# Gated delta core: the last convolution tap of a value pair moved from the step of the taps to the step of the activation

## The diff under test

The three taps that DVE adds for a pair were all added in the step `taps`. Now taps 1 and 2 are added there, and tap 3 in the next step, `silu`, behind DVE's part of the inverse in that step. Each tap is two instructions, one for each channel block. Nothing else changes: ACT still waits for tap 3 before it applies silu.

```diff
-            def value_taps_dve(self, dve, s):
+            def value_taps_dve(self, dve, s, taps):
                 dve.wait_ge(self.g_tap3, 2 * s + 2)
-                for k in range(1, 4):
+                for k in taps:
                     for c in range(2):
...
             def value_dve(self, dve, B, i):
                 what, v = self.VALUES[B].get(i, ("", 0))
                 if what == "taps":
-                    self.value_taps_dve(dve, v)
+                    self.value_taps_dve(dve, v, (1, 2))
+                elif what == "silu":
+                    self.value_taps_dve(dve, v, (3,))
                 elif what == "back":
                     self.value_back_dve(dve, v)
```

## The computation

```python
def gated_deltanet_mixer(x, w_in, conv_w, a_log, dt_bias, norm_w, w_out):
    proj = x @ w_in
    qkv, z, b, a = jnp.split(proj, ...)
    qkv = jax.nn.silu(causal_depthwise_conv(qkv, conv_w))      # four taps along time
    q, k, v = jnp.split(qkv, [GDN_KEY_DIM, 2 * GDN_KEY_DIM], axis=-1)
    ...
    o = chunk_gated_delta_rule(q, k, v, g, beta)               # needs inv(I + A), chunks of 64
    o = o * lax.rsqrt(mean(o * o) + RMS_EPS) * norm_w
    o = o * jax.nn.silu(z)
    return o @ w_out
```

## Where the time went without the edit

| what | before |
|---|---|
| time, median of 3 | 1651.03 us (1648.91 to 1651.04) |
| profiled execution, its own time | 1647.32 us |
| its span | 1645.6 us |
| PE busy | 1610.9 us (98%) |
| DVE busy | 1010.1 us (61%) |
| ACT busy | 884.4 us (54%) |
| first to last tap of the value pairs (L1454) | 750.7 to 852.6 us |

### One profiled run, no edit

How to read it: one execution, slowest core, us unless ns; L and a number is a source line. 1 busy time by engine, 2 the same in 40 slices (tenths; PEclk the granted TensorE clock), 3 DMA queues, 4 the chain that set the end, 5 groups by cost and what they waited for, 6 DMA issues and landing times.

```text
span 1645.6 us, 25757 instructions
## 1 busy us (share of the span) xinstructions
PE 1610.9 (98%) x10213; PEld 1323.8 (80%) x10213; DVE 1010.1 (61%) x1572; ACT 884.4 (54%) x1376; POOL 133.2 (8%) x152
## 2 busy tenths in 40 slices
PE   8999999999999999999999999999998899999999
PEld 7888888888888888877887878888876687788887
DVE  5555565755556554687676676554666645766673
ACT  6454465645455543785555555443676533466662
POOL 2000001000000000204020010000210000002220
PEclk9999999999999999999999999999999999999999
DMA  8666565666557655542222458655532212456652
GB/s 275 190 181 191 179 205 166 205 184 187 190 165 217 183 187 175 193 152 80 90 79 82 125 167 229 183 189 166 178 120 89 78 31 90 153 175 183 177 181 90
DMA packets 209240, 261.76 MB, mean 159 GB/s; under 512 B 21803, under 2 KB 145122, under 8 KB 209122
## 3 DMA queue, kind: packets, MB, share of 16 engines
q1 hardware_dynamic: 208834, 259.60, 51.4%
q10 hardware_dynamic: 288, 0.52, 0.1%
HBM read 259.01 MB, written 1.05 MB: 158 GB/s over the span
## 4 chain that ended last, share of the span: by engine, by line
PE 86%; DVE 7%; ACT 4%; issue 1%; POOL 1%; DVEq 0%; ACTq 0%
PE acc L459 25%; PE acc L461 24%; PE acc L460 24%; DVE low L434 2%; PE tr L717 1%; ACT high L424 1%; PE aux L1004 1%; PE tr L535 1%; PE tr L3477 1%; DVE gdn_cv L1454 1%; PE aux L1012 1%; PE aux L2728 1%; PE aux L1019 0%; PE acc L3075 0%; DVE gdn_kf L1385 0%
## 5 line engine op out<-in xcount | busy, mean ns | idle before, releaser
L434 DVE TENSOR_TENSOR low<-raw,high 128x1024 fp32r<-128x1024 f32 (+1 forms) x488 | 590.3, 1225 | 402.1 <-ACT high L424 401.2
L424 ACT ACTIVATE high<-raw 128x1024 fp32r<-128x1024 f32 (+1 forms) x488 | 503.8, 1047 | 354.1 <-PE acc L461 344.3
L459 PE MATMUL acc<-high,xh 128*128 128x512 f32 (+1 forms) x1344 | 540.3, 402 | 4.4 <-DVE low L434 2.9
L461 PE MATMUL acc<-high,xl 128*128 128x512 f32 (+1 forms) x1344 | 523.2, 389 | 0.0
L460 PE MATMUL acc<-low,xh 128*128 128x512 f32 (+1 forms) x1344 | 521.7, 388 | 0.0
L459 PEld LDWEIGHTS acc<-high,xh 128*128 128x128 f32 x1344 | 253.5, 189 | 59.0 <-issue 6.2
L461 PEld LDWEIGHTS acc<-high,xl 128*128 128x128 f32 x1344 | 253.2, 188 | 53.5
L460 PEld LDWEIGHTS acc<-low,xh 128*128 128x128 f32 x1344 | 254.1, 189 | 46.9 <-issue 0.7
L459 PE MATMUL acc<-high,hh 128*128 128x512 f32 x472 | 185.7, 393 | 0.0
L461 PE MATMUL acc<-high,hl 128*128 128x512 f32 x472 | 183.9, 390 | 0.0
L460 PE MATMUL acc<-low,hh 128*128 128x512 f32 x472 | 183.7, 389 | 0.0
(11 more groups left out here) (472 smaller groups left out, 1656.2 us busy)
## 6 DMA issues: line engine op xcount, KB each, us to landing
raw<-in_ffn_w_gate_up SPq DMA_DIRECT2D x350, 256.0 KB, 3.2
raw<-in_ffn_w_down SPq DMA_DIRECT2D x176, 256.0 KB, 3.0
raw<-in_gdn_w_in SPq DMA_DIRECT2D x96, 256.0 KB, 3.0
raw<-in_ffn_up SPq DMA_DIRECT2D x88, 256.0 KB, 3.2
raw<-in_w_in SPq DMA_DIRECT2D x72, 256.0 KB, 2.9
raw<-in_sc_w_in SPq DMA_DIRECT2D x48, 256.0 KB, 3.2
raw<-in_ffn_down SPq DMA_DIRECT2D x44, 256.0 KB, 3.0
raw<-in_gdn_w_out SPq DMA_DIRECT2D x32, 256.0 KB, 3.0
```

Source lines behind the costliest of these rows:

```text
L424: nc.scalar.activation(high[t % HIGHS][:, 0:n], raw[t % RAWS][:, 0:n], ACT.Copy).then_inc(high_ready, 1)
L434: nc.vector.tensor_tensor(low[t % RAWS][:, 0:n], raw[t % RAWS][:, 0:n], high[t % HIGHS][:, 0:n].bitcast(F32), ALU.subtract).then_inc(low_r ...
L459: nc.tensor.matmul(o, a, wh, start=(k0 + kk == 0), stop=False)
L461: mm = nc.tensor.matmul(o, b, wh, start=False, stop=(k0 + kk == k - 1))
```

## Forecast, written ahead of the run

The prediction took TensorE to bound the delta core, with engines working in program order. Its terms, -0.6 - 0.6 - 0.2 + 0.15 + 2.2, summed to +1.0 us, giving 1652.0 us, range 1649.3 to 1654.6.

## On the chip

Run time stayed within half a per cent, up by 0.21%.

| what | before | after |
|---|---|---|
| time, median | 1650.97 us (22 runs) | 1653.86 us (22 runs) |
| ratio, 95% interval | | 1.0021 (1.0015 to 1.0028) |
| profiled execution, its own time | 1647.32 us | 1654.89 us |
| its span | 1645.6 us | 1652.5 us |
| mean granted TensorE clock in it | 0.995 | 0.993 |

The account below looks back on a forecast made before the run.

Parts of the forecast that it names:

- within 0.2%: Whole kernel: time within 0.2% of before, chance 0.89; faster by over 0.2% had 0.03, slower by over 0.2% had 0.08.
- the path of the delay: Start of round 2: moved last tap delays ScalarE's silu, then its accumulator copy, then TensorE's next product in that bank; 2.2 us lost.
- pair 14: Last tap moves into round 2's first step; TensorE's product at 838.16 us starts near 840.4, losing 2.2 us.
- Pair 8: TensorE's 0.89 us wait for the inverse's update behind the taps shrinks; gain 0.6 us after a possible 0.1 to 0.2 us silu wait.
- Pair 10: TensorE's 0.70 us wait for the inverse's update behind the taps shrinks; gain 0.6 us after a possible 0.1 to 0.2 us silu wait.
- Pair 9: Delta core, moved last tap: costs about 0.15 us.
- Pairs 11 to 13: Delta core, moved last taps: these pairs have slack, so nothing in the sum.
- Pair 15: Delta core, moved last tap: gains about 0.2 us.

## Looking back

### Why the prediction was right in its direction and short in its size

The prediction said 1652.0 us, 1.0 us slower, and within 0.2% as by far the likeliest. Measured were 1653.86 us, so the time lies in the stated range. But the slowdown is three times the forecast: 2.9 us or 0.18% by the medians, and 0.21% over all runs, at the edge of the 0.2% that was held to be likely. The prediction had the path of the delay right. That the time still lies in the range is owed to the range's width, since some 2 us of the cost have no term in its sum.

The main cause of the measured slowdown is a new idle gap of TensorE in the first step of round 2 of the inverse, which costs its own length and lowers the clock behind it. There the silu of pair 14 waits 2.19 us for its moved last tap; behind it in ScalarE's order stands the copy that empties the accumulator; and TensorE, which starts the next group of products in that bank, idles 2.80 us in place of 0.50. With the taps of pair 14 put back and the seven other pairs left split, the kernel took 1649.74 us, 1.1 us less than before. With pair 14 alone split, it took 1654.17 us, 3.3 us more than before.

Point by point, by instructions matched in the two traces:

- Pair 8, forecast to gain 0.6 us because the update of the inverse no longer stands behind six tap instructions: 0.52 us. Pair 10, forecast 0.6: 0.53 us. Both gaps ahead of the update vanished, and in both the turn back of the pair waited 0.2 us for the later silu, as forecast.
- Pair 9, forecast to cost 0.15 us: 0.23, as its turn back now waits for the silu too. Pairs 11 to 13, forecast to have slack: no change. Pair 15, forecast to gain 0.2: 0.2.
- Pair 14, forecast to lose 2.2 us, with TensorE's product at 840.4 us: it lost 2.31 us, at 840.02. The profile had put the old 0.50 us wait down to a low part of a tile, and the prediction read it as a wait for the accumulator instead. The trace after names the copy, and in both traces the copy ends 0.14 us ahead of the product (838.02 and 838.16 before, 839.88 and 840.02 after).
- Sum of the delays: forecast +1.0 us, measured +1.28 us.

What the prediction lacked is a term: it priced a new idle gap by its length alone and took TensorE's clock as given. The change ran at a mean granted clock of 0.9927 over 34 executions, before at 0.9941 over 55. The difference of 0.0014, with a standard error of 0.0003, over 1651 us is an estimate of 2.3 us, if TensorE sets the pace everywhere. Within one kernel's own runs 0.001 of clock went with 1.3 us on average over all kernels, which gives 1.8 us. With 1.3 us of delay that is 3.1 to 3.6 us, and the difference of the mean times is 3.4 us, with a standard error of 0.4. So some 2 us, probably more than half of the cost, is clock and not wait.

That the gap causes it is shown by what goes with it. With pair 14 alone split, the granted clock was 0.54 for the 7 us behind the gap, which cost 2.75 us beyond the wait; no trace without the open gap, five in all, has half clock at that place. With seven pairs split and pair 14 put back, the gap was 0.50 us again and the clock 0.9942. A delay of 1.4 us without a gap, from six extra products in a later block, left the clock at 0.9945. And with the gap filled by small products that nobody reads, the clock was 0.9946 for the whole change and 0.9950 for pair 14 alone, though the filler was twice as long as meant and pushed TensorE further back; the mean time was still 1 us less than with the gap open, with a standard error of 0.5. Since these clocks lie above the 0.9941 of before, the filler by itself may have added to them; the kernel with pair 14 put back is free of that.

The half clock does not follow the gap each time. Of three traces with the open gap, one has it for about 7 us behind the gap, one for a shorter time (0.66 over 5 us), and one not at all. Lying so differently in executions of the same code, it looks like chance with odds that the gap raises; three traces are too few to show the odds. The Trainium skill, "TensorE: Matmul & The Clock Gate", section "What's actually happening", says that the clock gate looks at activity on a time grid of its own, which does not start with the kernel. The traces agree in that equal code got its half clock in different places. The trace with none behind the gap has 4.8 us more of missing clock in the second mixer, from 1190 to 1310 us, than the trace of before. Six further traces lie between the two, with the open gap and without it alike, so nothing shows that the change makes the clock there worse.

### What to carry to other kernels

Moving work behind a wait moves every consumer of it too, and in program order everything that stands behind those consumers; ask for each instance what comes next on the waiting engine, since here six instances were harmless or gained, one cost 0.23 us, and the one followed by an accumulator's copy decided the result. A kernel that keeps TensorE busy should price a new idle gap of some microseconds above its length: here 1.3 us of net delay became 3.4 us, and the mean clock of many executions showed it where a single trace did not. When a releaser in a list makes little sense (a tile split five tiles ahead), look at which bank the waiting instruction writes.

### What the runs showed of the hardware

- An idle gap of 2.8 us on TensorE, in a stage where it is otherwise busy, was followed by half clock in two of three traces, for about 7 us in one of them, and in none of five traces without that gap. Products of 512 columns then came every 0.43 us in place of 0.23. Gaps of 0.5 to 0.9 us in the same stage of the kernel before were not followed by it (granted clock 1.00 from 745 to 795 and from 830 to 850 us).
- The spread of times of one kernel is largely its clock: the 22 runs of the change reach from 1650.7 us, at 0.995, to 1658.2 us, at 0.990.
- A product of plain 32-bit values, 128 x 128, counts as two instructions of 0.11 us each on TensorE: twenty took 4.4 us.
